# The key multiplication on GpSimd waits for the running sum on VectorE

**Profile.** One profiled execution on the slowest core, in us unless ns is written; L12 is line 12 of the kernel. 1 busy time (PEld: TensorE's weight loads), 2 busy tenths in 40 slices (PEclk: granted clock), 3 DMA queues, 4 the chain that ended last, 5 costly groups with the idle time before them and its releaser, 6 DMA issues.

```text
span 1880.9 us, 22820 instructions; the slowest of 8 cores (1856.9 to 1880.9 us)
## 1 busy us (share of the span) xinstructions
PE 1455.1 (77%) x6714; PEld 575.3 (31%) x6844; DVE 1024.3 (54%) x1521; ACT 694.2 (37%) x839; POOL 697.7 (37%) x536
## 2 busy tenths in 40 slices
PE   2687577777647777687799898478299997899998
PEld 1343232222212222222233233233044443344443
DVE  3477478997738897788745554642022233322222
ACT  1220054555526665566556665421011122211111
POOL 1148456676416676576634530134033000000000
PEclk9798787888869898998899999789699999899999
DMA  9314533433264555654598873659999432244221
GB/s 178 116 68 145 135 102 111 127 120 118 73 116 122 137 140 141 197 138 119 122 213 140 133 126 110 173 86 211 167 162 155 73 111 103 93 81 74 46 80 67
DMA packets 67437, 231.88 MB, mean 123 GB/s; under 512 B 8486, under 2 KB 8742, under 8 KB 62710
## 3 DMA queue, kind: packets, MB, share of 16 engines
q0 software_dynamic: 46224, 164.35, 42.7%
q1 hardware_dynamic: 21094, 66.07, 10.5%
HBM read 299.14 MB, written 28.45 MB: 174 GB/s over the span
## 4 chain that ended last, share of the span: by engine, by line
PE 48%; DVE 20%; DMA 14%; issue 9%; ACT 5%; POOL 2%; SPq 1%; DVEq 1%; ACTq 0%; another core or an unknown queue 0%; POOLq 0%
PE ps L839 16%; PE ps L817 5%; PE ps L844 4%; DVE arena L1104 4%; DVE arena L1119 4%; DMA arena<-cache_v,arena 3%; DVE arena L1106 3%; PE ps L936 3%; PE ps L794 3%; PE ps L912 3%; DMA arena<-x 3%; PE ps L805 3%; DVE arena L1114 3%; DMA arena<-x1s 3%; DMA arena<-w_m 2%
## 5 line engine op out<-in xcount | busy, mean ns | idle before, releaser
L1426 POOL TENSOR_TENSOR arena<-arena 128x1024 f32<-128x1024 f32 x128 | 302.3, 2362 | 52.0 <-DVE arena L1240 27.9
L839 PE MATMUL ps<-arena 128*128 128x512 bf16 (+1 forms) x1724 | 317.9, 338 | 2.2 <-issue 0.3
L1005 ACT ACTIVATE arena<-ps,arena 128x1024 bf16<-128x1024 f32 (+1 forms) x160 | 164.3, 1027 | 263.7 <-PE ps L913 256.7
L817 PE MATMUL ps<-arena 128*128 128x512 bf16 x748 | 202.8, 417 | 42.6 <-DMA arena<-w_m 37.6
L979 ACT ACTIVATE arena<-ps,arena 128x1024 f32<-128x1024 f32 (+1 forms) x160 | 164.2, 1026 | 115.1 <-PE ps L881 71.3
L1366 POOL DMA_INDIRECT arena<-cache_v,arena x128 | 131.4, 1027 | 183.4 <-PE ps L805 147.0
L839 PEld LDWEIGHTS ps<-arena 128*128 128x128 bf16 x1760 | 146.0, 98 | 173.4 <-issue 13.3
L1302 DVE TENSOR_TENSOR arena<-ps,arena 128x512 bf16<-128x512 f32 (+1 forms) x110 | 62.5, 584 | 249.6 <-PE ps L839 249.5
L1366 POOL DMA_INDIRECT arena<-cache_k,arena x128 | 136.4, 1066 | 115.0 <-DVE arena L1119 91.7
L1071 ACT ACTIVATE arena<-ps 128x512 f32<-128x512 f32 (+1 forms) x110 | 56.3, 512 | 314.3 <-PE ps L839 314.3
L844 PE MATMUL ps<-arena 128*128 128x512 bf16 (+1 forms) x732 | 168.0, 389 | 1.0 <-issue 0.2
(11 more groups left out here) (144 smaller groups left out, 1704.1 us busy)
## 6 DMA issues: line engine op xcount, KB each, us to landing
arena<-w_m POOLq DMA_DIRECT2D x32, 768.0 KB, 8.0
arena<-w_gu POOLq DMA_DIRECT2D x22, 1024.0 KB, 8.1
arena<-x SPq DMA_DIRECT2D x32, 512.0 KB, 8.0
arena<-x1s SPq DMA_DIRECT2D x32, 512.0 KB, 3.8
x1s<-arena SPq DMA_DIRECT2D x16, 512.0 KB, 3.6
y<-arena SPq DMA_DIRECT2D x16, 512.0 KB, 2.7
arena<-w_d POOLq DMA_DIRECT2D x2, 2816.0 KB, 35.8
kp<-arena SPq DMA_DIRECT2D x16, 256.0 KB, 2.7
```

The source lines that it names most:

```text
L817: return pe.matmul(out, w[:, off + n, :], rhs[:, n, :], start=st, stop=sp_)
L839: return pe.matmul(out[:, 0:nn], w[:, 0 if kd == "fg" else 1, n, (f % 2) * 128:(f % 2) * 128 + 128], h2[:, n, c0:c0 + nn], start=st, stop=sp_)
L1005: act.activation(w_t[s % 2][:, :, cols(s):512], pz(s)[:, :, cols(s):512], AF.Exp, bias=sbb[:, h:h + 1]).then_inc(wt_made, 1)
L1426: pool.tensor_tensor(k3, k3, qb_t.unsqueeze(1).broadcast_to([128, TK, 512]), ALU.mult).then_inc(k_multiplied, 1)
```

**Old kernel.**

| | us |
|---|---|
| median of 3 runs (1879.57 to 1882.77) | 1880.39 |
| the profiled execution | 1882.51 |
| its span on the slowest core, core 4 (the cores: 1856.9 to 1880.9) | 1880.9 |
| PE busy | 1455.1 (77%) |
| VectorE busy | 1024.3 (54%) |
| ScalarE busy | 694.2 (37%) |
| GpSimd busy | 697.7 (37%) |
| L1426, GpSimd's key multiplication, 128 times, 2362 ns each | 302.3 |
| L1119, VectorE's reduction of the keys, 128 times, 1211 ns each | 155.0 |
| share of VectorE in the chain that ended last | 20% |

**Computes.**

```python
z = jnp.einsum('bqhd,bkhd->bhqk', q, k) * (HEAD_DIM ** -0.5) + bias
log_1m = jnp.where(mask, jax.nn.log_sigmoid(-z), 0.0)
suffix = lax.cumsum(log_1m, axis=3, reverse=True) - log_1m
w = jnp.where(mask, jnp.exp(log_sigmoid(z) + suffix), 0.0)
return jnp.einsum('bhqk,bkhd->bqhd', w, v)
```

**Modification.** The item `K` of a slot now stands directly behind the step's `sum` in the list, ahead of `tri`, the filler and everything else of that step; before it stood last in the slot. And GpSimd's multiplication waits, beside the landing of its keys, until VectorE has cast the running sum of that same step (not in the meta steps, which have no sum). The 16 items during the convolution have no such wait. Items of other kinds stay at the end of their slots.

```diff
+        k_slot = {}
...
             emit("sum", s)
+            if dec and dec[0][0] == "K":
+                k_slot[dec[0]] = s
+                sample_item(dec.pop(0))
             emit("tri", s)
             if s + 1 < NS:
                 emit("exp1", s + 1)
...
             elif last(s):
                 emit("odrain", s)
-            if dec:
+            if dec and dec[0][0] != "K":
                 sample_item(dec.pop(0))
...
                     pool.wait_ge(k_land[j % 3], 16 * (j // 3 + 1))
+                    if it in k_slot and not is_meta(k_slot[it]):
+
+                        pool.wait_ge(Sb_made, number["sum", k_slot[it]])
                     pool.tensor_tensor(k3, k3, qb_t.unsqueeze(1).broadcast_to([128, TK, 512]),
                                        ALU.mult).then_inc(k_multiplied, 1)
```

**Outcome.** The edit saved 4.1% of the run time.

| | before | after |
|---|---|---|
| median, us | 1881.36 (1879.57 to 1882.77) | 1804.34 (1798.40 to 1811.31) |
| ratio, 95% interval | | 0.9592 [0.9554, 0.9631] |
| profiled: spans of the cores, us | 1856.9 to 1880.9 | 1777.0 to 1800.0 |
| core 4: its span, us | 1880.9 | 1795.1 |

A forecast was written before the change was run, and what follows sets the result against it. VectorE's running sum, lengthened by GpSimd's key multiplication, was taken to bound the step. Pair add 70, f32 add 30 and cast 48 us made 148 us; two thirds, about 100 us, gave 1780 us, range 1735 to 1838 us.

The forecast's parts named there:

- What bounds the step: VectorE's three running-sum instructions bound the step: 1138, 1001 and 827 ns beside GpSimd's key multiplications, 420, 693 and 427 without.
- How the collision arises: VectorE's reduction at a slot's end releases a gather; the next GpSimd multiplication follows it, just when the next sum starts.
- The overlap is removed: GpSimd's 2.4 us multiplication starts at the sum's cast, beside the reduction and PSUM drains: 148 us of VectorE time.
- The factor of two thirds: Not all 148 us of VectorE's sum time will be won; two thirds is taken, about 100 us.
- What takes some back: Fillers pushing a multiplication into the next sum, and ScalarE or TensorE bounding the step instead; no separate size given.
- The other side: GpSimd, released late, falls behind; VectorE and TensorE wait 0.3 us more in 112 steps: 34 us, 1914 us; slower 0.05.

**Why the prediction was right, and where it was off.**

The main cause of the measured 77 us: before, 102 of the 112 key multiplications of the attention on core 4 (2.36 us each, on GpSimd) held an instruction of VectorE's running sum until they ended, and the next step's scores waited for the sum. The change, which puts the multiplication behind the cast of the sum both in the list and by a wait, leaves 68 of the 112, nearly all on the first instruction of the next sum, and takes about half of the standstill away. With the multiplication cut to a sixteenth of its columns and nothing else changed, the kernel before took 1744.63 us instead of 1881.21, with the pair add, f32 add and cast at 439, 694 and 428 ns instead of 1030, 926 and 741. The busy time of the four sum groups on core 4, beside the time of each kernel, over six kernels:

| kernel | sum groups, us | time, us |
|---|---|---|
| item moved behind the sum, no wait | 454.2 | 1923.12 |
| before | 390.6 | 1881.21 |
| wait alone, item last in its slot | 351.3 | 1830.01 |
| the whole change | 304.0 | 1804.34 |
| the whole change, short multiplication | 242.3 | 1734.11 |
| before, short multiplication | 224.9 | 1744.63 |

The time follows the length of the sums, though not microsecond for microsecond, and the last two stand 10.5 us the other way round.

- **What bounds the step.** The prediction took it to be the sum on VectorE, lengthened by the multiplication. Right: from 300 us to the end of the key items, the sums and the key reduction made 37% of the chain of waits before and 21% after, and the attention fell from 912.1 to 825.5 us on core 4, where the span fell by 85.8 us.
- **How the collision arises.** The prediction said that VectorE's reduction releases a gather and the multiplication behind it, just when the next sum starts. This is one route of several. Before the change, 18 of the 112 multiplications on core 4 came directly behind a gather that had waited for a reduction, 39 behind a cast or a weight load of GpSimd's filler work, and most of the rest behind a gather that had begun as soon as the multiplication before it ended. With the item moved and no wait, 42 of 111 take the route that the prediction named; the cast then takes 1381 ns on average, and the kernel takes 1923.12 us.
- **The overlap is removed.** This step was only half right. The prediction laid the multiplication beside the reduction and drains alone. In fact the next step's pair add mostly begins 1 to 2 us after the cast, while the multiplication runs: it still takes 892 ns against 420 undisturbed. Taking the length above the undisturbed one of each instruction of the attention on core 4, the excess was 78.6 us on the pair add, 29.8 on the f32 add and 50.1 on the cast, 158.5 in all. The prediction had 148 us, from 300 us on; the key items of the attention begin at 248 us and not at about 300. After the change it is 60.8 + 4.6 + 14.0 = 79.4 us. So half was removed, not all.
- **The factor of two thirds.** The prediction won 100 us by taking two thirds of 148. The measured gain was 77 us. The form of the sum in a head's first step, which the prediction left out, lost another 21.7 - 14.1 = 7.6 us, so 79.1 + 7.6 = 86.7 us of sum time went away on core 4, where the attention became 86.6 us shorter. That these two agree so closely is chance. Over the eight cores the sums lost 75.0 us on average and the attention 81.5; with the wait alone it was 33.9 and 51.5 us, and with the short multiplication in the kernel before 160.7 and 123.9. A microsecond less of sum was thus worth between 0.8 and 1.5 us. The mis-sized term is the share removed, about half where the prediction had all of it; the third that it then took off was meant for other losses, so that 100 came as near to 77 as it did is in part luck.
- **What takes some back.** The prediction named fillers that push a multiplication into the next sum. The filler work itself does it: the casts of projected keys and values and the merge additions on GpSimd now come behind the multiplication and hold f32 adds and casts. 18.4 us of the excess that is left overlaps those operations in the timeline; before, none of the excess of these two instructions did.
- **The other side.** That GpSimd would fall behind did not come about. On core 4 its idle time ahead of the multiplication rose from 52.0 to 125.8 us, and VectorE's wait for a product only from 10.8 to 15.1 us.
- **Wait or order.** The wait alone gives 51 us, the item's place alone costs 42 us, and the place on top of the wait gives 26 us. With the item ahead of GpSimd's filler work and the wait, 85 of the 112 multiplications in the attention start within 0.3 us of a cast's end, against 37 of 112 with the wait and the item last; so the place seems to matter mostly because it makes the wait work. With short multiplications place and wait together are worth 10.5 us.

The Trainium skill, in "SBUF — State Buffer", section "Who interferes with whom", has GpSimd share one pair of SBUF ports with VectorE: a VectorE instruction with two SBUF inputs contends with a GpSimd instruction that reads SBUF, a cast can contend in a two-port mode, a `tensor_reduce` on this chip never does, and the loser "fully blocks" rather than slows. The traces agree: held pair adds end 0.28 to 0.29 us behind GpSimd's end in the median, held f32 adds 0.56 us and held casts 0.29 us, while the reduction takes 1.21 us inside a multiplication and clear of one.

What stays open: the granted TensorE clock during the attention's key items rose as well, from 0.86 (238 to 928 us) to 0.91 (239 to 832 us) on core 4, a mean between its levels of 1.2 and 2.4 GHz, and TensorE's busy time there fell from 503.0 to 469.6 us for about the same matmuls (1942 and 1960 records). How much of the gain came through the clock and how much through the waits was not separated. Nor was it tried what would free the pair add too.

**What to carry to other kernels.**

When instructions of VectorE show a mean well above their shortest length, look in the timeline for a GpSimd instruction that ends just before they do; the excess times the count is an estimate of the VectorE time that the overlap costs (here 158.5 us on core 4), and a version with that GpSimd work cut short gives an upper bound (here 137 us in the time). Placing GpSimd's work took both a wait that keeps it behind the critical VectorE work and a place in its own queue ahead of less urgent work; a new place without the wait moved the collision onto a later instruction and cost 42 us. Count what VectorE does in the time of one GpSimd instruction after the release: whatever critical work falls in it, here the next pair add, is still held.

**What the runs showed of the hardware.**

- A held VectorE instruction can have begun before the GpSimd instruction that holds it, by the starts in the profile: the f32 add at 645.48 us, the multiplication at 645.65 us, and the add lasted 3.08 us instead of 0.69 while the multiplication kept its 2.36 us. Ten of the 13 held f32 adds of the kernel before on core 4 began first in this way. The Trainium skill, in "SBUF — State Buffer", section "Who interferes with whom", gives the ports to whoever issues first. By these starts the later one had them; the profile does not show when the ports were really taken. Other places of the same trace agree with the page: a pair add that began at 614.60 us kept its 0.42 us, and the multiplication that began at 614.69 us took 2.54 us.
- The GpSimd multiplication itself hardly suffers: 2362 ns on average before, 2359 ns after, on core 4; of the 128 before, four took 2.46 to 2.54 us, each begun 0.03 to 0.18 us behind a VectorE add or cast that kept its own length.
- Drains out of PSUM are not held: the 64 copies of 128x512 f32 from PSUM (L1269) took 685 ns on average both before and after, and after the change (L1274 there) 29 of them lay wholly inside a multiplication, with a median of 681 ns.
